# Stick-breaking weights by sigmoids and a running product along the keys, in a hybrid attention layer on eight cores

## The chip, the cores and the metric

The kernel runs on the 8 cores of one Trainium2 chip. Each core computes 128 of the 1024 rows of the output, plus two rows before its own that the causal convolution of the second half needs, and no data passes between cores. The time is device microseconds of the slowest core. Before the change it is 443.52 us (median of 3 runs, 443.38 to 443.65).

## The reference, cut to what matters

One layer: RMSNorm, one combined projection, differential attention (the softmax family, called d below), stick-breaking attention (called s below), gates, an output projection, and a gated feed-forward block (FFN) with a causal convolution. The change is in the stick-breaking part alone, 8 heads of 64 columns:

```python
def stick_breaking_attention(q, k, v):
    """A[t,s] = beta[t,s] * prod_{s<j<t}(1-beta[t,j]), s < t."""
    ...
        z = jnp.einsum('bqhd,bkhd->bhqk', qb, kb).astype(jnp.float32) * scale
        causal = kpos[None, :] < qpos[:, None]
        log_beta = jax.nn.log_sigmoid(z)
        log_keep = jnp.where(causal, jax.nn.log_sigmoid(-z), 0.0)
        after = lax.cumsum(log_keep, axis=3, reverse=True) - log_keep
        w = jnp.where(causal, jnp.exp(log_beta + after), 0.0)
        outs.append(jnp.einsum('bhqk,bkhd->bqhd', w, vb.astype(jnp.float32)))
```

## The kernel before, in words

Every core rotates the sequence so that its own 128 rows stand last; Q = 130 is these rows and the two halo rows, 1024 keys are 8 tiles of 128. Products that need more precision than one pass are split: a tile is written as a high part and a low part (hi on ScalarE, lo on VectorE), and three products are added. ScalarE is ACT, VectorE is DVE, GpSimd is POOL, TensorE is PE, and SP is the queue that issues nearly all DMAs.

The weights are 122 slots of 128x1024, used in the order of `SLOTS`. The first 24 slots (keys K, values V and queries Q of both families) pass through four raw buffers RA, so slot n waits until slot n-4 has been used; SP issues them in order. From slot 24 on (gates, diff_out, sb_out, out, FFN) twelve more buffers RBW are there, once all values are done. The raw weights of K and V are split by ACT and DVE (`hi`, line 706, `lo`, line 938) before PE uses them.

One list of steps, `steps`, fixes the order on every engine: each engine walks through it and runs its own share of each step, waiting on semaphores. `project` (line 437) puts the projection of a slot in one or more parts, and between the parts it puts steps of the attention from a `fill` list. So PE always has a projection between two steps of a chain on other engines. `ev` steps read a projection's bank of PSUM; three banks take turns from the third stick-breaking key slot on, and a projection waits (`wait_bank`, line 413) until its bank was read.

Stick-breaking before (`sb`, lines 825, 1124, 1304 and 1520): 32 tiles, 4 pairs of heads by 8 tiles of keys, from the last key to the first. A tile holds keys on partitions and the 2x130 queries of two heads as 260 columns. PE makes z (3 products), ACT and DVE the softplus of z by Exp and Ln, DVE splits it in hi and lo, PE adds its sums over later keys by two triangular matrices (`suffix` with 2 products, and `prefix`, 2 products that complete the tile's sum for the next one, not after a pair's last tile), DVE forms the argument, ACT takes Exp twice, POOL subtracts to get the low part, and PE multiplies with the values (2 products). `subln` is the norm of the other family's result (square on ACT, sums over a matrix of ones on PE, line 1516), `sub_y` its scaling on DVE.

Of the kernel before, what the change touches and what calls it, by code (L numbers as in the profile page):

```python
# [19 lines left out]
P = 128  # L20
# [29 lines left out]
PACK = [("sb_mask", 2 * Q), ("pad", KT), ("real", KT), ("keep", 1), ("g_ffn", KT), ("g_sub", 1),  # L50
# [15 lines left out]
def weight_slots():  # L66
# [23 lines left out]
    one("Q", "s", 0)  # L90
    k_blocks("s", 2, 3)
    one("Q", "s", 1)
    k_blocks("s", 3, 4)
    one("Q", "s", 2)
# [62 lines left out]
def build(nc, t, out):  # L157
# [8 lines left out]
    with ctx:  # L166
# [7 lines left out]
        suffix = sbuf(ctx, "suffix", [P, P], f32r)  # L174
        prefix = sbuf(ctx, "prefix", [P, P], f32r)
# [5 lines left out]
        sb_mask = col["sb_mask"].rearrange("p (j q) -> p j q", j=2)  # L181
# [39 lines left out]

        three = ExitStack()
        QD = sbuf(three, "QD", [P, NH, 2, Q], f32r)
        QZ = sbuf(three, "QZ", [P, 2, NH, HROWS], f32r)
        BT = sbuf(three, "BT", [P, NH, WIN])
        BTH = sbuf(three, "BTH", [HROWS, 2, WIN])
        RB = sbuf(three, "RB", [P, S])
# [7 lines left out]
        QB = sbuf(three, "QB", [P, NPAIR, 2, 2 * Q], f32r)  # L235
        ZC = sbuf(three, "ZC", [P, 4, 2 * Q])
        AB = sbuf(three, "AB", [P, 2, 2 * Q])
        WF = sbuf(three, "WF", [P, 3, 2 * Q])
        WX = sbuf(three, "WX", [P, 3, 2, 2 * Q], f32r)
        YT = sbuf(three, "YT", [P, 2, Q])  # L240
        SPR = sbuf(three, "SPR", [P, 4, 2, 2 * Q], f32r)
        SU = sbuf(three, "SU", [P, 2, NH * Q])
# [7 lines left out]
        tri = sbuf(two, "tri", [P, P])  # L250
# [43 lines left out]
        s_mem, s_tri = sem("st_memsets"), sem("st_triangles")  # L294
# [5 lines left out]
        s_bt, s_z, s_re = sem("st_bias"), sem("st_zeros"), sem("st_real_rstd")  # L300
        p_mm, k_hi = sem("pr_products"), sem("pr_keys_hi")
        p_evd, p_evv = sem("pr_read"), sem("pr_values_read")
        q_hi, q_lo, q_ls = sem("q_hi"), sem("q_diff_lo"), sem("q_sb_lo")
# [7 lines left out]
        b_z, b_zc, b_zm, b_ab = sem("b_z"), sem("b_z_copied"), sem("b_z_masked"), sem("b_abs")  # L311
        b_e, b_ln, b_sp = sem("b_exp"), sem("b_ln"), sem("b_softplus")
        b_sh, b_sl, b_ti = sem("b_sp_hi"), sem("b_sp_lo"), sem("b_suffix")
        b_ar, b_wh, b_we, b_wl = sem("b_arg"), sem("b_weight_hi"), sem("b_weight"), sem("b_weight_lo")
# [157 lines left out]
        def diff_pair(u):  # L472
            i = 3 * u
            return [[("score", i, 0)], [], [("turn", i)], [("score", i + 1, 0), ("score", i + 1, 1)], [], [],
                    [("turn", i + 1)], [], [("av", i + 1)], [("score", i + 2, 0), ("score", i + 2, 1)], [], [],
                    [("turn", i + 2)], [], [("av", i + 2)] + ([("zero_q",)] if u else [])]

        NT = NPAIR * KT
        tiles = [(p, j) for p in range(NPAIR) for j in reversed(range(KT))]
# [23 lines left out]
        project_to(at["K", "s"][2])  # L503

        order = [("sb", s) for s in range(-4, NT + 2)]
        beside = [[x] for x in order[:16]] + [order[16:18], order[18:20], order[20:21], order[21:22]]
        beside[1].insert(0, ("subln",))
        for h in range(NH):
            beside[3 + h // 2].append(("sub_y", h))
        project_to(at["V", "s"][-1] + 1, beside)  # L510
        read_late()
        del order[:22]
        main = [[x] for x in order]
        slots_left = FIRST_HELD - n

        steps_left, done = len(main) - 2, 0
        for i in range(slots_left):
            upto = steps_left * (i + 1) // slots_left
            todo, done = main[done:upto], upto
            project_to(n + 1, [sum(todo, [])])  # L520
        project_to(n + 2, main[done:])
        steps.append(("y_last",))
# [22 lines left out]
        stream(("ev", late.pop()))  # L545
        stream(("ev", NG - 3))
# [1256 lines left out]
```

## Time and profile before

| | |
|---|---|
| median of 3 runs | 443.52 us |
| profiled execution, its own time | 443.7 us |
| its span on the slowest core (core 1), first to last instruction | 441.7 us |
| spans of the eight cores | 438.8 to 441.7 us |
| PE's share of the chain that ended last | 89% |
| PE busy | 428.4 us, 97% |
| DVE busy | 273.2 us, 62% |
| ACT busy | 220.9 us, 50% |
| POOL busy | 38.6 us, 9% |

The span and what lies around it (2.0 us) make the profiled time. Busy time of PE is modelled from pipelined starts, so the distance from one start to the next is the better price of a matmul. In the chain of waits, times are already such distances.

### The profile page before, as it was taken

Reading aid. Unit: us, or ns where it says so; the run is one execution under the profiler, and the core shown is the slowest. Engines: PE = TensorE matmul, PEld = TensorE weight load, DVE = VectorE, ACT = ScalarE, POOL = GpSimd, SP = SyncE. Lnnn points to the kernel's source line nnn. Section 1 sums busy time; section 2 is a strip of 40 time slices with the busy share of each in tenths; the row PEclk is TensorE's granted clock in tenths of the full one; section 3 lists DMA queues with packets and bytes.
Section 4 is the critical chain, followed back from the end, with each engine's and each line's share of the span. In section 5 each row is a group of like instructions: output and inputs, shape, how many; then the busy total and the mean of one; then the engine's idle time right before and its main releaser. Section 6 shows DMA issues by size and latency. Waiting matters only on the chain.

```text
span 441.7 us, 7774 instructions; the slowest of 8 cores (438.8 to 441.7 us)
## 1 busy us (share of the span) xinstructions
PE 428.4 (97%) x2974; PEld 388.6 (88%) x2974; DVE 273.2 (62%) x597; ACT 220.9 (50%) x444; POOL 38.6 (9%) x58
## 2 busy tenths in 40 slices
PE   7999999999999999999999989999999999999993
PEld 6789997799977899887999989999999988888992
DVE  2695714574124634345888887873483887777784
ACT  3883422323232332355576656553295776666564
POOL 1005000100000010002222222230000000000001
PEclk9999999999999999999999999999999999999998
DMA  7993030222101100202130079998799999999701
GB/s 223 278 296 114 1 111 33 96 92 100 49 0 49 47 2 1 95 1 96 49 145 1 1 217 316 330 368 244 250 288 334 298 341 319 331 307 332 256 0 49
DMA packets 21477, 71.34 MB, mean 162 GB/s; under 512 B 2424, under 2 KB 3868, under 8 KB 21440
## 3 DMA queue, kind: packets, MB, share of 16 engines
q1 hardware_dynamic: 21152, 70.32, 49.1%
q10 hardware_dynamic: 288, 0.52, 0.4%
q8 instruction: 24, 0.39, 0.4%
q14 instruction: 13, 0.11, 0.1%
HBM read 70.31 MB, written 0.52 MB: 160 GB/s over the span
## 4 chain that ended last, share of the span: by engine, by line
PE 89%; DVE 4%; DMA 3%; ACT 2%; issue 1%; SPq 0%; POOL 0%; DVEq 0%; ACTq 0%
PE PS L1391 13%; PE PS L1410 10%; PE PS L1377 10%; PE PS L1436 9%; PE PS L1617 8%; PE PS L1637 7%; PE PS L1674 5%; PE PS L1348 4%; PE PS L1596 3%; PE PS L1478 3%; PE PS L1567 2%; DMA XT<-in_xt 2%; PE PS L1548 2%; PE PS L1581 2%; PE PS L1509 2%; PE PS L1425 2%
## 5 line engine op out<-in xcount | busy, mean ns | idle before, releaser
L1391 PE MATMUL PS<-HT,WA 128*128 128x512 f32 x288 | 70.5, 397 | 0.0
L1391 PEld LDWEIGHTS PS<-HT,WA 128*128 128x128 f32 x288 | 52.9, 188 | 12.7 <-issue 0.7
L1377 PE MATMUL PS<-WA,HT 128*128 128x256 f32 x384 | 47.9, 282 | 0.0
L1410 PE MATMUL PS<-WA,HT 128*128 128x256 f32 x384 | 47.4, 283 | 0.0
L1410 PEld LDWEIGHTS PS<-WA,HT 128*128 128x128 f32 x384 | 46.0, 188 | 0.9 <-issue 0.8
L1377 PEld LDWEIGHTS PS<-WA,HT 128*128 128x128 f32 x384 | 46.4, 188 | 0.4 <-issue 0.4
L1617 PEld LDWEIGHTS PS<-H,RBW 128*128 128x128 f32 x288 | 34.9, 190 | 1.4
L711 ACT ACTIVATE WA<-RA 128x1024 fp32r<-128x1024 f32 x23 | 24.2, 1051 | 23.5 <-DMA RA<-in_weights 12.8
L1617 PE MATMUL PS<-H,RBW 128*128 128x130 f32 x288 | 35.2, 275 | 0.0
L1308 POOL TENSOR_TENSOR WX<-WF,WX 128x260 fp32r<-128x260 f32 x32 | 25.1, 785 | 109.3 <-ACT WF L842 109.3
L940 DVE TENSOR_TENSOR WA<-RA,WA 128x1024 fp32r<-128x1024 f32 x23 | 28.0, 1219 | 4.3 <-ACT WA L711 4.1
L1436 PE MATMUL PS<-HQ,RA 128*128 128x130 f32 x256 | 30.6, 274 | 0.0
L1436 PEld LDWEIGHTS PS<-HQ,RA 128*128 128x128 f32 x256 | 29.7, 190 | 0.1
L1058 DVE CUSTOM_DVE_ANT_1 PS<-PS,packed 128x768 f32<-128x768 f32 (+1 forms) x10 | 9.6, 965 | 31.1 <-PE PS L1478 16.9
L787 ACT ACTIVATE PR<-PS,nmax 128x1024 f32<-128x1024 f32 (+1 forms) x10 | 11.2, 1116 | 32.4 <-DVE nmax L1061 26.8
L1348 PE MATMUL PS<-HT,WA 128*128 128x512 f32 x96 | 23.4, 399 | 2.5 <-ACT WA L693 1.5
L1348 PEld LDWEIGHTS PS<-HT,WA 128*128 128x128 f32 x96 | 17.7, 187 | 7.9 <-ACT HT L689 2.1
L1637 PE MATMUL PS<-WA,HX 128*128 128x512 f32 (+1 forms) x90 | 22.4, 390 | 0.0
L831 ACT ACTIVATE ZC<-PS,rr 128x260 f32<-128x260 f32 x24 | 11.4, 477 | 21.2 <-PE PS L1567 14.0
L940 DVE TENSOR_TENSOR WA<-RBW,WA 128x1024 fp32r<-128x1024 f32 x18 | 21.9, 1217 | 0.0
L1147 DVE TENSOR_TENSOR WF<-ZC,PS 128x260 f32<-128x260 f32 x32 | 13.5, 421 | 11.4 <-PE PS L1534 11.2
L1674 PE MATMUL PS<-WA,GH 128*128 128x512 f32 x78 | 20.3, 400 | 0.0
(175 smaller groups left out, 785.8 us busy)
## 6 DMA issues: line engine op xcount, KB each, us to landing
RBW<-in_weights SPq DMA_DIRECT2D x72, 512.0 KB, 8.8
RA<-in_weights SPq DMA_DIRECT2D x48, 512.0 KB, 6.3
XT<-in_xt SPq DMA_DIRECT2D x7, 512.0 KB, 13.0
RA<-in_weights SPq DMA_DIRECT2D x4, 256.0 KB, 8.7
XO<-in_xt SPq DMA_DIRECT2D x1, 520.0 KB, 13.4
BT<-in_rel_win SPq DMA_DIRECT2D x1, 512.0 KB
GF<-in_norm_final_g SPq DMA_DIRECT2D x1, 512.0 KB, 8.2
XT<-in_xt ACTq DMA_DIRECT2D x1, 256.0 KB, 6.8
```

Source lines behind the costliest of these rows:

```text
L711: act.activation(pair(n)[:, 0, :], raw(n), ACT.Copy).then_inc(w_hi, 1)
L940: dve.tensor_tensor(pair(n)[:, 1, :], raw(n), pair(n)[:, 0, :].bitcast(f32), ALU.subtract).then_inc(w_lo, 1)
L1147: dve.tensor_tensor(WF[:, s % 3, :], ZC[:, s % 4, :], bank(6, 2 * Q), ALU.subtract).then_inc(b_ar, 1)
L1308: pool.tensor_tensor(WX[:, x % 3, 1, :], WF[:, x % 3, :], WX[:, x % 3, 0, :].bitcast(f32), ALU.subtract).then_inc(b_wl, 1)
L1348: last = pe.matmul(bank(groups[2 * n + c][4]), w[:, i, k, :], HT[:, j, k, c * 512:(c + 1) * 512], start=k == 0 and i == j, stop=k == KT - ...
L1377: last = pe.matmul(PS[:, groups[g][4], part % 2 * 256:(part % 2 + 1) * 256], HT[:, j, 4 * kh + k, part * P:(part + 1) * P], w[:, i, k, :], ...
L1391: last = pe.matmul(bank(groups[g][4]), w[:, i, k, :], HT[:, j, k, c * 512:(c + 1) * 512], start=k == 0 and i == j, stop=k == KT - 1 and i ...
L1410: last = pe.matmul(PS[:, groups[g][4], x * 256:(x + 1) * 256], HT[:, j, 4 * kh + k, kt * P:(kt + 1) * P], w[:, i, k, :], start=kh == 0 and ...
L1436: last = pe.matmul(bank(groups[g][4], Q), w[:, k, :], HQ[:, k, :], start=k == 0, stop=k == KT - 1)
L1617: last = pe.matmul(bank(2 * (f % 2), Q), w[:, k, :], H2[:, k, :], start=k == 0, stop=k == KT - 1)
L1637: last = pe.matmul(bank(2 * (g % 2) + 1, width), HX[:, a, k, :], w[:, b, x, :], start=k == 0 and a == b, stop=k == KT - 1 and a == 1)
L1674: last = pe.matmul(bank(4 + c), GH[:, f % 4, a, :], w[:, b, c * 512:(c + 1) * 512], start=f == 0 and a == b, stop=f == NF - 1 and a == 1)
```

## The change

The scores are laid out the other way: queries on partitions, keys along the free axis, 1024 columns for one head, as the differential family has them. ACT takes two sigmoids, `BETA` of z and `KEEP` of -z. DVE runs a product along the keys from the last to the first (`tensor_tensor_scan` on a reversed view), in two halves of 512, the last half first; the second half starts from the first half's end. POOL multiplies `BETA` with the product that lies one key later. PE then transposes the weights by tiles (`wt`), ACT and DVE write their high and low parts, and PE multiplies with the values (`wav`). The two halo rows of four heads are gathered in 36 partitions as one item, so there are 10 items: per group of four heads one halo item and four heads. The softplus, the triangular matrices and `zero_q` go away. The keys are now scaled by `RB` on DVE before they are split (before, only those of the d family were). The slots of the queries stand one place earlier, the step `subln` is split in `subln` and `norm`, and the steps are placed by a written list.

The core of the diff:

```diff
     k_blocks("s", 0, 2)
     v_halves("s", 0)
     one("Q", "s", 0)
+    one("Q", "s", 1)
     k_blocks("s", 2, 3)
-    one("Q", "s", 1)
+    one("Q", "s", 2)
     k_blocks("s", 3, 4)
-    one("Q", "s", 2)
     one("Q", "s", 3)
     v_halves("s", 1)
...
+        project_to(at["K", "s"][2], [[("subln",)]])
...
+        project_to(FIRST_HELD + 2, [many(*x.split()) for x in (
+            "norm0 z0 sig0", "scan0 sub_y0 sub_y1", "z1 sig1 sub_y2 sub_y3", "scan1", "wt0 sig2", "scan2", "wt1", "",
+            "wav0 y0 wt2", "", "wav1 y1 z2 sig3", "scan3 sig4", "scan4", "wt3", "z3 sig5", "wav2 y2 wt4 scan5", "",
+            "wav3 y3 z4 sig6", "wt5 scan6 sig7", "scan7", "", "wt6", "", "", "wav4 y4 wt7", "", "", "wav5 y5 z5 sig8",
+            "scan8 sig9", "scan9", "", "wt8", "", "wav6 y6 wt9", "")])
...
 @block.scalar
                     if kind == "K":
                         act.wait_ge(p_mm, g + 1)
-                        if fam == "d":
-                            act.wait_ge(p_sc, 2 * i + part + 1)
-                        else:
+                        act.wait_ge(p_sc, 2 * i + part + 1 + (2 * NH if fam == "s" else 0))
+                        if fam == "s":
...
+                def sig(x):
+                    rows, g, _, b = sb_item(x)
+                    act.wait_ge(b_m, g + 1)
+                    if x >= 2:
+                        act.wait_ge(b_w, 2 * (x - 1))
+                        act.wait_ge(b_tr, 2 * (x - 1))
+                    for c in (1, 0):
+                        at, got = slice(512 * c, 512 * c + 512), PS[0:rows, b + c, :]
+                        act.activation(KEEP[0:rows, x % 2, at], got, ACT.Sigmoid, scale=-1.0).then_inc(b_kp, 1)
+                        act.activation(BETA[0:rows, x % 2, at], got, ACT.Sigmoid).then_inc(b_be, 1)
...
 @block.vector
+                        x = i if fam == "d" else NH + i
+                        dve.wait_ge(q_hi, x + 1)
+                        dve.tensor_tensor(QD[:, i, 1, :], QF[:, i % 2, :], QD[:, i, 0, :].bitcast(f32),
+                                          ALU.subtract).then_inc(q_lo, 1)
+                        dve.wait_ge(q_lo, 2 * x + 1)
+                        for r in range(2):
+                            rows, c = slice(64 * r, 64 * r + 64), MAP * r + HALO * (i % 2)
+                            last = dve.tensor_copy(QZ[rows, :, i, c:c + HALO],
+                                                   QD[rows, i, :, 0:HALO].bitcast(f32))
+                        last.then_inc(q_lo, 1)
...
+                def scan(x):
+                    rows = sb_item(x)[0]
+                    for c in (1, 0):
+                        dve.wait_ge(b_kp, 2 * x + 2 - c)
+                        keep = KEEP[0:rows, x % 2, 512 * c:512 * c + 512][:, ::-1]
+                        later = 1.0
+                        if c == 0:
+                            dve.wait_ge(b_sc, 2 * x + 1)
+                            later = KEEP[0:rows, x % 2, 512:513]
+                        dve.tensor_tensor_scan(keep, keep, ones[0:rows, 0:1].to_broadcast((rows, 512)), later,
+                                               ALU.mult, ALU.mult).then_inc(b_sc, 1)
...
 @block.gpsimd
+                def scan(x):
+                    ...
+                        w = BETA[0:rows, x % 2, 512 * c:512 * c + 512]
+                        pool.tensor_tensor(w, w, KEEP[0:rows, x % 2, 512 * c + 1:512 * c + 513],
+                                           ALU.mult).then_inc(b_w, 1)
...
 @block.tensor
-                def sb(s):
...
+                def z(g):
+                    u, r = divmod(g, 3)
+                    if r == 0:
+                        pe.wait_ge(q_lo, 2 * (NH + 2 * u + 2))
...
+                    pairs = (2 * u, 2 * u + 1) if r == 0 else (2 * u + r - 1,)
+                    for c in range(2):
+                        for p in pairs:
+                            for a, b in ((0, 0), (1, 0), (0, 1)):
+                                for x in range(2 if r else 1):
+                                    at = slice(64 * x, 64 * x + 64)
+                                    keys = KB[p][:, b, c * 512:(c + 1) * 512]
+                                    q, keys = (QD[at, p, a, HALO:Q], keys[at]) if r else (QZ[:, a, p, :], keys)
+                                    last = pe.matmul(PS[0:P if r else HROWS, 4 + 2 * x + c, :], q, keys,
+                                                     start=p == pairs[0] and a == b, stop=p == pairs[-1] and b == 1)
...
+                def wt(x):
+                    rows, _, h, b = sb_item(x)
...
+                    for j in reversed(range(KT)):
+                        if j % 4 == 3:
+                            pe.wait_ge(b_w, 2 * x + 2 - j // 4)
...
+                def wav(h):
+                    p, r = divmod(h, 2)
+                    pe.wait_ge(b_hc, h + 1)
+                    pe.wait_ge(*read(last_group("V", "s", p // 2)))
+                    if h:
+                        pe.wait_ge(b_y, h)
+                    for j in reversed(range(KT)):
+                        if j % 4 == 3:
+                            pe.wait_ge(b_wl, 2 * h + 2 - j // 4)
+                        last = pe.matmul(bank(3, 2 * Q), VS[p // 2][:, j, p % 2, 2 * r * 64:(2 * r + 2) * 64],
+                                         WX[:, j, :, :].rearrange("p a q -> p (a q)"),
+                                         start=j == KT - 1, stop=j == 0)
+                    last.then_inc(b_av, 1)
```

How the instructions move. First PE around the first scores; L1567 and L1537 are the scores z, L1391 and L1382 the keys' projection, L1436 and L1427 that of queries and gates, L1516 and L1507 the sums of the norm. Before:

```order
L1436 MATMUL PS<-HQ,RA 128x130 x8
L1391 MATMUL PS<-HT,WA 128x512 x12
L1567 MATMUL PS<-QB,K0 128x260 x3
L1391 MATMUL PS<-HT,WA 128x512 x12
L1516 MATMUL PS<-SU,ones 128x260 x2
L1567 MATMUL PS<-QB,K0 128x260 x3
L1391 MATMUL PS<-HT,WA 128x512 x12
L1567 MATMUL PS<-QB,K0 128x260 x3
L1391 MATMUL PS<-HT,WA 128x512 x12
L1567 MATMUL PS<-QB,K0 128x260 x3
L1436 MATMUL PS<-HQ,RA 128x130 x8
```

With the change:

```order
L1427 MATMUL PS<-HQ,RA 128x130 x16
L1382 MATMUL PS<-HT,WA 128x512 x12
L1507 MATMUL PS<-SU,ones 128x260 x2
L1537 MATMUL PS<-K0,QZ 36x512 x3
L1537 MATMUL PS<-K1,QZ 36x512 x3
L1537 MATMUL PS<-K0,QZ 36x512 x3
L1537 MATMUL PS<-K1,QZ 36x512 x3
L1382 MATMUL PS<-HT,WA 128x512 x24
L1537 MATMUL PS<-K0,QD 128x512 x12
L1382 MATMUL PS<-HT,WA 128x512 x12
L1427 MATMUL PS<-HQ,RA 128x130 x8
L1553 MATMUL PS<-ident,BETA 128x36 x8
```

The second query slot now stands before the third key slot; scores come in pieces of 12 matmuls of 512 columns instead of 3 of 260, the halo item's first, and L1553 are the transposes of the weights.

Then ACT at the same place. L711 and L701 are `hi`, the high part of a weight slot (raw_loaded names the raw buffer that it waits for); L777 and L762 are the high parts of the queries, L816 and L800 the square of `subln`, L768 and L755 the values. Before:

```order
L711 ACTIVATE WA<-RA 128x1024 [waits pr_products,raw_loaded3]
L768 ACTIVATE VS0<-PS,rr 128x4x64 [waits d_out,pr_products]
L768 ACTIVATE VS0<-PS,rr 128x4x64
L777 ACTIVATE QB<-QF 64x130 [waits st_zeros,pr_read]
L777 ACTIVATE QB<-QF 64x130
L816 ACTIVATE SU<-Y 128x520 [waits d_y]
```

With the change:

```order
L755 ACTIVATE VS0<-PS,rr 128x4x64 [waits d_out,pr_products]
L755 ACTIVATE VS0<-PS,rr 128x4x64
L800 ACTIVATE SU<-Y 128x520 [waits d_y]
L701 ACTIVATE WA<-RA 128x1024 [waits pr_products,raw_loaded0]
L762 ACTIVATE QD<-QF 128x130 [waits d_max,pr_read] x2
L806 ACTIVATE SU<-PS,eps 128x260 [waits sub_sum]
L806 ACTIVATE SU<-PS,eps 128x260
L809 ACTIVATE SU<-SU 128x520 [waits sub_root]
L810 ACT_TABLE_LOAD
L821 ACTIVATE KEEP<-PS 36x512 [waits b_masked]
```

The `hi` of the fourth key slot waited for raw buffer 3 and stood before the last values; it now waits for raw buffer 0 and stands behind them, ahead of the high parts of the first two query slots.

Last DVE at the end of the values and the first gates. L1002 and L998 are the low parts of the values (which frees their bank), L1042 and L1031 read a gate's bank, L1120 is the scan, L1127 the halo's low part, L1109 the mask on z. Before:

```order
L1155 SCALAR_TENSOR_TENSOR AB<-ZC,AB 128x260 [waits b_ln]
L1160 CAST SPR<-AB 128x260 [waits b_suffix,b_softplus]
L1162 TENSOR_TENSOR SPR<-AB,SPR 128x260 [waits b_sp_hi]
L1002 SCALAR_TENSOR_TENSOR VS1<-PS,rr,VS1 128x4x64 [waits pr_values_hi]
L1002 SCALAR_TENSOR_TENSOR VS1<-PS,rr,VS1 128x4x64
L1042 TENSOR_TENSOR GD<-PS,RBQ 128x130 [waits pr_products]
L1140 TENSOR_SCALAR AB<-ZC 128x260 [waits b_sp_lo,b_z_copied]
L1147 TENSOR_TENSOR WF<-ZC,PS 128x260 [waits b_av,b_suffix]
```

With the change:

```order
L1109 TENSOR_TENSOR PS<-PS,packed 128x2x256 [waits b_z]
L998 SCALAR_TENSOR_TENSOR VS1<-PS,rr,VS1 128x4x64 [waits pr_values_hi]
L998 SCALAR_TENSOR_TENSOR VS1<-PS,rr,VS1 128x4x64
L1127 TENSOR_TENSOR WH<-PS,WH 128x64 [waits b_halo_hi]
L1120 SCALAR_TENSOR_TENSOR KEEP<-KEEP,ones 128x512 [waits b_keep]
L1120 SCALAR_TENSOR_TENSOR KEEP<-KEEP,ones 128x512 [waits b_products,b_keep]
L1031 TENSOR_TENSOR GD<-PS,RBQ 128x130 [waits pr_products]
L1120 SCALAR_TENSOR_TENSOR KEEP<-KEEP,ones 128x512 [waits b_keep]
L1120 SCALAR_TENSOR_TENSOR KEEP<-KEEP,ones 128x512 [waits b_products,b_keep]
L1031 TENSOR_TENSOR GD<-PS,RBQ 128x130 [waits pr_products] x2
```

Between the last values and the first gates there now stand two scans of 512 columns instead of single steps of 260 columns, two more before the next two gates, and the low parts of the last values stand behind a mask.

## Rows read from the trace of the kernel before

**Rows 1.** Busy time by stretch; columns: stretch, us, PE, PEld, DVE, ACT, POOL, PEclk, DMA

```profile
180.00:200.00 20.00, 19.20 (x109) 16.36 (x108) 10.13 (x26) 8.65 (x19) 0.00 (x0) 1.00 0.16 53
200.00:220.00 20.00, 19.11 (x120) 16.61 (x118) 14.45 (x36) 12.03 (x30) 4.88 (x5) 1.00 0.22 79
260.00:280.00 20.00, 18.85 (x165) 18.83 (x165) 15.23 (x48) 11.26 (x31) 4.47 (x6) 1.00 1.00 308
```

**Rows 2.** Chain of waits around the stick-breaking stretch: start us, us, what

```profile
177.37 2.85 PE PS L1377 x24
...
181.26 0.83 ACT VS L768 x2
182.12 0.88 DVE VS L1002 x2
...
186.19 2.80 PE PS L1391 x12
188.99 0.88 PE PS L1516 x4
...
198.36 4.54 DMA RA<-in_weights
...
264.90 1.79 PE PS L1436 x16
...
307.28 7.17 PE PS L1581 x64
```

**Rows 3.** PE in order of time, one stick-breaking step: start us, us, instruction

```profile
210.45 0.40 PE L1525 MATMUL PS<-SPR,prefix 128*128 128x260 f32 x2
210.68 0.40 PE L1534 MATMUL PS<-SPR,suffix 128*128 128x260 f32 x2
210.93 0.40 PE L1548 MATMUL PS<-WX,VS 128*128 128x260 f32 x2
211.16 0.52 PE L1567 MATMUL PS<-QB,K 128*128 128x260 f32 x3
```

**Rows 4.** Chain of waits, scores and transposes of the d family

```profile
125.43 2.78 PE PS L1478 x12
...
133.82 0.61 PE PS L1498 x8
...
137.41 1.59 PE PS L1478 x12
...
147.59 0.87 PE PS L1498 x8
```

**Rows 5.** ACT groups by form: count, busy us, mean ns of one, idle before

```profile
L711 ACT ACTIVATE WA<-RA 128x1024 fp32r<-128x1024 f32 x23 | 24.2, 1051 | 23.5 <-DMA RA<-in_weights 12.8 <-PE PS L1410 3.4 <-PE PS L1391 2.7
...
L754 ACT ACTIVATE K<-PS 128x512 fp32r<-128x512 f32 x16 | 9.4, 592 | 14.7 <-DVE PS L1012 13.2 <-PE PS L1391 1.6
...
L773 ACT ACTIVATE QD<-QF 128x130 fp32r<-128x130 f32 x4 | 1.2, 304 | 2.3 <-DVE QF L1019 2.3
```

**Rows 6.** DVE groups by form

```profile
L940 DVE TENSOR_TENSOR WA<-RA,WA 128x1024 fp32r<-128x1024 f32 x23 | 28.0, 1219 | 4.3 <-ACT WA L711 4.1
...
L1012 DVE TENSOR_TENSOR PS<-PS,RB 128x512 f32<-128x512 f32 x8 | 5.5, 691 | 0.0
...
L1029 DVE CAST QZ<-QD 64x4 fp32r<-64x4 f32 x8 | 1.3, 164 | 0.2
```

**Rows 7.** POOL group, the one product of 512 columns

```profile
L1302 POOL TENSOR_TENSOR X1S<-ZR,GF 128x512 f32<-128x512 f32 x1 | 1.3, 1266 | 136.5 <-DVE ZR L1244 136.5
```

**Rows 8.** DVE in order of time, one cast twice

```profile
254.96 0.30 DVE L1160 CAST SPR<-AB 128x260 fp32r<-128x260 f32 x1
...
259.13 0.72 DVE L1160 CAST SPR<-AB 128x260 fp32r<-128x260 f32 x1
```

**Rows 9.** Busy time by stretch at the end of the span, columns as in Rows 1

```profile
435.00:436.00 1.00, 0.42 (x2) 0.00 (x0) 1.00 (x2) 0.41 (x1) 0.00 (x0) 1.00 0.00 0
...
439.00:440.00 1.00, 0.00 (x0) 0.00 (x0) 0.00 (x0) 0.00 (x0) 0.00 (x0) 0.59 0.74 279
```

More of the change, by code:

```diff
@@ L502, in build, with many @@
         project_to(at["Q", "s"][0], diff_pair(1))
[L503 to L522, printed above, removed]
+        project_to(at["K", "s"][2], [[("subln",)]])
+        def many(*names):
+            return [(x.rstrip("0123456789"), int(x.lstrip("abcdefghijklmnopqrstuvwxyz_"))) for x in names]
+        project_to(FIRST_HELD + 2, [many(*x.split()) for x in (
[4 rows of a table added]
         def stream(*more):
@@ L607, in halo_cols, with sb_item, sb_halo @@
             return PS[:, 4:6, 0:4 * HROWS].rearrange("p a (k c) -> p a k c", k=4)[:, :, :, c:c + 2 * HALO]
-        def z_read(x):
-            def masked(y):
-                return tiles[y][1] >= KT - 2
-            return b_zm if masked(x) else b_zc, sum(1 for y in range(x + 1) if masked(y) == masked(x))
+        def sb_item(x):
+            u, r = divmod(x, 5)
+            if r == 0:
+                return HROWS, 3 * u, None, 4
+            return P, 3 * u + 1 + (r - 1) // 2, 4 * u + r - 1, 4 + 2 * ((r - 1) % 2)
+        def sb_halo():
+            return PS[:, 3, :].rearrange("p (k r c) -> p k r c", k=KT, r=2)[:, :, :, 0:2 * HALO]
         def so_banks(i):
@@ L728, in _ @@
                 square(KT - 1)
-                act.wait_ge(s_tri, 1)
-                act.activation(suffix[:, :], tri[:, :], ACT.Copy).then_inc(s_tri, 1)
-                act.activation(prefix[:, :], tri[:, :], ACT.Copy, scale=-1.0, bias=1.0).then_inc(s_tri, 1)
                 def scales():
+                    act.wait_ge(s_mem, 6)
                     for c in range(2):
@@ L817, in subln, with norm @@
                                    ACT.Square).then_inc(n_sq, 1)
+                def norm(_):
                     act.wait_ge(n_ss, 1)
@@ new lines, in wt @@
+                def wt(x):
+                    rows, _, h, b = sb_item(x)
+                    if h is None:
+                        if x:
+                            pe.wait_ge(b_y, NPAIR)
+                        else:
+                            pe.wait_ge(*read(max(g for g in range(NG) if groups[g][4] == 3)))
+                    for j in reversed(range(KT)):
+                        if j % 4 == 3:
+                            pe.wait_ge(b_w, 2 * x + 2 - j // 4)
+                        w = BETA[0:rows, x % 2, j * P:(j + 1) * P]
+                        o = PS[:, 3, j * 64:j * 64 + rows] if h is None else PS[:, b + j // 4, j % 4 * P:(j % 4 + 1) * P]
+                        last = pe.transpose(o, w, ident[0:rows, 0:rows])
+                        if j % 4 == 0:
+                            last.then_inc(b_tr, 1)
```

323 lines of the change are left out of this document (125 added, 198 removed).

## Prediction, written before the changed kernel was run

> **What bounds the kernel now.** The page gives PE 97% of the span, and the chain of waits is PE for 89% of it, so the first view is the busy time by stretch. From 20 to 420 us PE is full in every stretch of 20 us but three [rows 1], and all three lie in the stick-breaking part: 20.00 - 19.20, 20.00 - 19.11 and 20.00 - 18.85 leave 2.84 us of waits. The second view, the chain, bounds that part. It runs from 177.37 + 2.85 = 180.22 us, the end of the first values, to 307.28 us, the start of sb_out: 127.06 us [rows 2]. Both kernels do the same projections in it: 4 queries, 16 gates and 4 diff_out at 1.79 us, 8 parts of keys at 2.80, 8 of values at 2.85, and the norm's sums at 0.88 [rows 2], together 43.0 + 22.4 + 22.8 + 0.9 = 89.0 us. What is left, 127.1 - 89.0 - 2.8 = 35.3 us, is PE's time for stick-breaking. ACT and DVE are busy 12 to 15 of 20 us there [rows 1], and their work counts only where PE stands still for it.
>
> **What PE loses and gains.** From start to start a prefix takes 0.23 us, a suffix 0.25 and a product with the values 0.23 [rows 3], about 0.12 for each matmul of 260 columns. A tile has 3 + 2 + 2 + 2 of them; 32 tiles, less 4 prefixes, have 280, or 33.6 us. The 1.7 us to the 35.3 are seams between some 124 short pieces. Every new piece on PE has a row of its own form. The scores are those of the d family: 2.78 us for a halo item of 12 matmuls and 1.59 for a pair of heads [rows 4], and 2 x 2.78 + 4 x 1.59 = 11.9 us. Transposes take 0.87 us for a head and 0.61 for a halo item [rows 4], and 8 x 0.87 + 2 x 0.61 = 8.2 us. The 64 products with the values keep their shape, 64 x 0.12 = 7.7 us. That is 27.8 us; with some 40 pieces I allow 0.5 us of seams, 28.3. PE's own work falls by 35.3 - 28.3 = 7.0 us, and the 2.84 us of waits belong to steps that go away. So 9.8 us are to be had, and the question is which new waits take from it.
>
> **First wait: the query slots.** The second query slot now stands ahead of the third keys, so the fourth keys move one slot back and take the raw buffer of the first query slot. Their DMA starts when that projection ends, 180.22 + 1.79 = 182.01 us. A DMA of this kind needed 4.54 us to land [rows 2], hence 186.55. ACT works in order, and its `hi` of these keys stands ahead of the high parts of the first two queries; before, the chain had this `hi` start at the end of the values. From there: `hi` 1.05, high part of the first query 0.30 [rows 5]; on DVE its low part, which I price like the 0.30 of that pass of 130 columns, and two small copies, 2 x 0.16; the low half of the keys, 1.22 [rows 6]; then the second query with four passes, reading, high, low at 0.30 each and the copies at 0.33. That is 186.55 + 1.05 + 0.30 + 0.63 + 1.22 + 1.23 = 190.98, and with some 0.3 for hand-overs 191.25. PE has two queries, a part of keys and the norm ahead of the halo scores and is there at 180.22 + 3.58 + 2.80 + 0.88 = 187.48. The wait is 3.8 us. Everything behind it on PE moves along; the other chains only gain slack by it. Its bounds: nothing, if the DMA lands in time, and 4.5 if ACT needs longer.
>
> **Second and third wait: the first gates.** Three banks take turns, so the third gate needs the bank of the last two value tiles read, and the fourth that of the first gate. ACT reads the values behind the four sigmoids of a head, which wait for the mask behind the scores z4. From the end of z4: mask 0.69 [rows 6], four sigmoids, high parts 0.83, low parts 0.88 [rows 2], 0.2 for hand-overs. No row shows a sigmoid of 512 columns; a copy of that size is 0.59 [rows 5], a DVE pass 0.69 [rows 6]; I take 0.65, and the sum is 5.2 us. PE needs two gates and the halo's transposes, 1.79 + 0.61 + 1.79 = 4.2, and waits 1.0. The first gate's read then stands behind the halo's low part (0.2) and two scans: 5.0 + 0.2 + 2T + 0.3 + 0.2 after z4, against 5.2 + 1.79 for PE, so the wait is 2T - 1.3.
>
> T, the scan of 512 columns, has no row. Below it is bounded by an ordinary pass, 0.69; from 512 to 1024 columns a pass grows by 1.22 - 0.69 = 0.53 [rows 6], so if every column, because it needs the one before, takes twice as long, T = 0.69 + 0.53 = 1.22. That is the row with the added streaming, and I take it, since the product does need the column before; the wait is 1.15 us, at 0.69 nearly none.
>
> By the Trainium skill (DVE: opcode table, instruction layouts, handler registers and perf-mode slots, section 6, Feedback) the built-in scan runs at half throughput. No run here shows it yet; by it the sum would stay as it is at T = 1.22.
>
> **What is hidden.** The scaling of the keys adds 8 DVE passes of 0.69 us [rows 6], half of them beside the d family, where PE never waits. Behind such a pass ACT's copy of the keys waits, and behind that the evacuation of transposes; one pass on that way costs 0 to 0.69, and I take 0. DVE has 20 scans, 16 subtractions and the masks instead of 160 passes of 260 columns. POOL's 20 products at about 1.27 [rows 7], one after the other behind each scan, end before their transposes, since wt6 is moved back by the waits above. The second half of the last values is another `hi` behind a DMA (4.54 us after the third query), and the second head's scan stands behind it; counted the same way it is ready 1.4 us before PE needs it. Table loads of ACT change places, under the halo scores and behind no PE step.
>
> Sum: 7.0 + 2.84 - 3.8 - 1.0 - 1.15 = 3.9 us. FFN is not touched, and its transfers start when buffers come free, so it moves along. The profiled execution took 443.7 us, 0.2 above the median; the forecast is 443.7 - 3.9 - 0.2 = 439.6 us.
>
> **Rivals.**
>
> *The first wait does not come.* If the keys' weights land some 4 us earlier, or the queries' copies overtake them, 3.8 more is gained: 435.8. Against it: the raw buffer is free only when the first query projection is done, and every engine is in order. 13%.
>
> *The stall cools PE.* The granted clock is 1.00 in all rows of the stretch, but after the last matmul (435.42) it falls: the row of 439 to 440 has 0.59, a mix of 2.4 and 1.2 GHz, so it fell at about 439.2, 3.8 us later [rows 9]. The first wait would be a standstill of that order. At half clock the halo scores alone would take 2.78 more: 442.4. By the Trainium skill (TensorE: Matmul & The Clock Gate, Part 1) an idle engine is gated to half clock until it has been busy again; the trace agrees with the fall, and no row shows the way back. Against it: 3.8 is an estimate on the edge. 15%.
>
> *The scan is the bound, and the kernel is slower.* DVE and POOL passes stretch each other: a cast of 0.30 takes 0.72 beside POOL's subtraction [rows 8], and a scan has two operands and runs beside POOL's products, which are as long as it is. With T = 2.2 the fourth gate waits 2 x 2.2 - 1.3 = 3.1, the fifth, behind two more scans and a gate's read, about 2T - 2.4 = 2.0, the tenth gate behind the scan of the last pair about 1.1, and the first product with the values 0.3: 6.5 instead of 1.15, 445.0 us. It decides at the place of the first gates, from T of about 2.0 on. Against it: the longest stretch in the row is 0.42. 9%.
>
> *Given back later.* The DMA engines are busy all the time at 260 to 280 us [rows 1]; if in FFN PE has to wait for weights, the gain ends there: 443.5. Against it: SP issues these transfers when PE frees a buffer, and PE waits for none of them now. 8%.
>
> **How the numbers follow.** The forecast has 55%. Its own range is 438.5 (T = 0.69, 1.05 less, a little more seam) to 441.0. The range of 8 in 10 reaches to the first rival below, and above over the cooled clock to no change: 435.8 to 443.6. It leaves out the slow scan and tails. 0.2%, about what can be told from no change here, is 0.9 us: faster is below 442.6. That takes the forecast, the first rival and most of the second, less what I may have missed: 0.78. The fourth rival and the rest of the second give 0.12 for the same, and the slow scan with other added waits 0.10.
>
> **What would show it.** PE should have one wait of some 3.8 us ahead of the first halo scores, released by DVE's small copies, with ACT idle for a weight DMA shortly before; some 2 us in all at the third and fourth gate, released by DVE; the scores, transposes and value products at 11.9, 8.2 and 7.7 us; sb_out starting 3.9 us earlier, at 303.4; from there the same times as before. The forecast is wrong in its sum if PE's work does not fall by 7 us, in its waits if PE stands at other places (transposes waiting for POOL above all), and in its last step if sb_out starts earlier and the end does not.

## The result: slower by 0.4%, not faster by 0.9%

The changed kernel takes 446.51 us (median of 20 executions, 442.64 to 466.25) against 443.89 us for the kernel before (20 executions). The ratio is 1.0039, with a 95% interval of 1.0025 to 1.0053: a little slower, where 439.6 us, some 0.9% faster, had been forecast, and outside the range (435.8 to 443.6). Some executions of every kernel are disturbed, at a lower clock on some cores; the ratios leave them out, and the median of the 15 undisturbed ones here is 445.71 us.

The profiled execution took 443.59 us, 2.1 us below that median, so it shows less of the loss than most. Its slowest core, core 5, answers to [rows 1] like this (columns: stretch, its length, then busy us of PE, PE's weight loads, DVE, ACT and POOL, then PE's granted clock, DMA share, GB/s):

```profile
180.00:200.00 20.00, 17.55 (x84) 12.30 (x83) 9.04 (x18) 6.86 (x12) 2.47 (x2) 0.91 0.24 79
...
260.00:280.00 20.00, 16.63 (x144) 16.26 (x145) 13.29 (x20) 3.14 (x6) 4.73 (x6) 1.00 1.00 312
280.00:300.00 20.00, 18.35 (x159) 17.47 (x158) 13.71 (x20) 6.20 (x12) 4.73 (x6) 1.00 0.98 340
```

PE stands still for 2.45, 3.37 and 1.65 us in these three. In [rows 1] it was 0.80 and 1.15 us in the first two; in the third, before the change, PE was never idle:

```profile
280.00:300.00 20.00, 20.00 (x176) 19.89 (x175) 14.47 (x42) 11.39 (x29) 5.95 (x8) 1.00 0.97 345
```

DVE and ACT are less busy than before. The first stretch has a clock of 0.91. The waits of PE on this core from 170 to 320 us (who waited, for whom; us in total, times, longest):

```profile
PE PS L1427 <- DVE GD L1031: 3.4, 2, 1.7
PE PS L1537 <- DVE QZ L1023: 2.5, 1, 2.5
PE PS L1427 <- DVE TD L1027: 1.6, 1, 1.6
PE PS L1566 <- POOL WX L1299: 0.9, 1, 0.9
```

The first three stand on all eight cores, at 2.3 to 2.6 for the halo scores (L1537) and 3.4 and 1.6 or 1.7 for gates (L1427); the fourth on this core alone. The halo scores wait as forecast, for DVE's small copies; the gates wait twice for the read of an earlier gate (L1031) and once for that of a diff_out (L1027).

One measure serves for all that follows: the stretch on each core from the start of the first query projection to the start of sb_out. Before, it is 125.9 to 126.0 us on five cores and 126.9 to 127.2 on the other three, the slowest one (127.1) among them. After, it is 126.2 to 126.6 on six cores, 128.1 on core 0 and 129.1 on core 5. From sb_out on nothing changed: on the slowest core the span runs on for 441.7 - 307.28 = 134.4 us before [rows 2] and 441.8 - 307.33 = 134.5 after.

### The first wait, and the clock behind it

The chain of waits on core 5 (start, us, what):

```profile
180.04 3.31 DMA RA<-in_weights
...
183.37 0.02 ACT WA L701
...
184.34 0.31 ACT QD L762
...
185.37 1.23 DVE WA L936
...
186.83 0.32 ACT QD L762
...
187.68 0.18 DVE QZ L1023
...
187.90 4.52 PE PS L1537 x12
192.42 5.46 PE PS L1382 x24
```

It is the chain of the forecast, step by step; only the DMA lands in 3.31 us instead of 4.54. But the scores behind it take 4.52 us, where a halo item of this shape took 2.78 [rows 4]. The granted clock shows why. Here is core 0 (same columns as in the stretches above):

```profile
187.00:188.00 1.00, 0.29 (x2) 0.17 (x3) 0.61 (x3) 0.97 (x3) 0.00 (x0) 1.00 0.03 12
188.00:189.00 1.00, 1.00 (x6) 0.51 (x5) 0.00 (x0) 0.98 (x2) 0.00 (x0) 0.95 0.07 16
...
190.00:191.00 1.00, 1.00 (x3) 0.36 (x2) 0.00 (x0) 0.00 (x0) 0.00 (x0) 0.50 0.00 0
...
192.00:193.00 1.00, 1.00 (x5) 0.79 (x4) 0.42 (x1) 0.42 (x1) 0.00 (x0) 0.84 0.00 0
```

PE is back at work at 187.7 us, and at the end of the next microsecond its granted clock falls to 0.50, the level of 1.2 GHz: three matmuls in a microsecond instead of six. In the fourth microsecond after that it rises again. On core 5 the clock falls as soon as the scores begin, at 187.9 us:

```profile
188.00:189.00 1.00, 1.00 (x3) 0.45 (x4) 0.00 (x0) 0.98 (x2) 0.00 (x0) 0.50 0.06 16
```

In this execution it happens on cores 0 and 5 alone; the other six waited as long and kept 1.00. Before, no core's clock falls between 4 and 434 us.

The time is that of the slowest core, so a loss that strikes other cores each time costs more than its mean. In the 15 executions of the changed kernel behind the ratio the mean over all cores' spans is 440.8 us, the mean of the slowest core 443.8; for the kernel before, in 35 such executions beside the experiments, 439.9 and 441.6. The mean core lost 0.9 us, the slowest 2.2. Of the 120 spans 13 have a mean clock of 0.990 or less, and these average 444.7 us; before, none of 280 has.

### The gates

The chain on core 5 further on:

```profile
255.38 0.71 DVE PS L1109
...
258.04 0.87 ACT VS L755 x2
258.93 0.88 DVE VS L998 x2
...
259.94 1.14 DVE KEEP L1120
...
261.18 2.20 DVE KEEP L1120
263.38 0.18 DVE GD L1031
263.56 2.08 DVE KEEP L1120
...
265.73 2.20 DVE KEEP L1120
267.93 0.20 DVE GD L1031
...
268.26 5.61 PE PS L1427 x48
```

L1109 is the mask behind the scores z4, L755 and L998 read the last values, and L1120 is the scan. The first scan takes 1.14 us from where it comes into the chain (1.24 in all), the next three 2.1 to 2.2. POOL's products (L1285) on the same core, in the timeline (last in brackets: the idle time before, and who ended it):

```profile
261.20 1.09 POOL L1285 TENSOR_TENSOR BETA<-BETA,KEEP 128x512 f32<-128x512 f32 x1 [8.00 <-DVE KEEP L1120]
263.45 1.09 POOL L1285 TENSOR_TENSOR BETA<-BETA,KEEP 128x512 f32<-128x512 f32 x1 [1.16 <-DVE KEEP L1120]
265.76 1.09 POOL L1285 TENSOR_TENSOR BETA<-BETA,KEEP 128x512 f32<-128x512 f32 x1 [1.21 <-issue]
```

Each product starts 0.02 to 0.03 us after the scan beside it, or while DVE reads a gate and is just about to scan, and lasts 1.09 us; that scan is longer by about as much, 2.20 - 1.24 = 0.96. The first has no product beside it. It is the scan that pays, though it has started first; the product is no longer for it.

Before the change the cast of [rows 8] that took 0.72 us at 259.13 instead of 0.30 stood beside this pass of POOL, which had begun 0.27 us earlier:

```profile
258.86 0.84 POOL L1308 TENSOR_TENSOR WX<-WF,WX 128x260 fp32r<-128x260 f32 x1 [1.74 <-ACT WF L842]
```

### The profile page after: what moved, and what is told of

Read it like the earlier page. It is cut to its first block, busy times and chain, and to the rows that moved or that the text cites. A ratio compares the mean times of both kernels' runs of the same rounds, so it can differ in the third digit from the quotient of the medians.

```text
span 441.8 us, 7365 instructions; the slowest of 8 cores (438.3 to 441.8 us)
## 1 busy us (share of the span) xinstructions
PE 424.9 (96%) x2910; PEld 380.3 (86%) x2910; DVE 264.7 (60%) x485; ACT 192.9 (44%) x344; POOL 35.5 (8%) x52
## 4 chain that ended last, share of the span: by engine, by line
PE 80%; DVE 8%; DMA 5%; ACT 2%; issue 2%; SPq 1%; POOL 1%; DVEq 0%; POOLq 0%; ACTq 0%
PE PS L1382 12%; PE PS L1368 10%; PE PS L1401 10%; PE PS L1617 8%; PE PS L1427 7%; PE PS L1637 7%; PE PS L1674 5%; DVE KEEP L1120 4%; PE PS L1596 3%; PE PS L1537 3%; DMA XT<-in_xt 3%; PE PS L1469 3%; PE PS L1339 2%; DMA RA<-in_weights 2%; PE PS L1566 2%; PE PS L1500 2%
## 5 line engine op out<-in xcount | busy, mean ns | idle before, releaser
L1382 PE MATMUL PS<-HT,WA 128*128 128x512 f32 x288 | 69.0, 394 | 0.0
L1382 PEld LDWEIGHTS PS<-HT,WA 128*128 128x128 f32 x288 | 53.2, 188 | 12.3 <-issue 1.1
L1368 PE MATMUL PS<-WA,HT 128*128 128x256 f32 x384 | 48.3, 284 | 0.0
L1401 PE MATMUL PS<-WA,HT 128*128 128x256 f32 x384 | 48.0, 285 | 0.0
L1368 PEld LDWEIGHTS PS<-WA,HT 128*128 128x128 f32 x384 | 46.8, 191 | 1.0 <-issue 0.7
L1401 PEld LDWEIGHTS PS<-WA,HT 128*128 128x128 f32 x384 | 46.6, 192 | 0.9 <-issue 0.8
L1120 DVE TENSOR_TENSOR_SCAN KEEP<-KEEP,ones 128x512 f32<-128x512 f32 (+1 forms) x20 | 35.9, 1796 | 2.7 <-ACT KEEP L821 1.5
L1427 PE MATMUL PS<-HQ,RA 128*128 128x130 f32 x256 | 31.0, 276 | 1.8 <-DVE GD L1031 1.7
L701 ACT ACTIVATE WA<-RA 128x1024 fp32r<-128x1024 f32 x23 | 24.2, 1052 | 18.0 <-DMA RA<-in_weights 12.3
L1427 PEld LDWEIGHTS PS<-HQ,RA 128*128 128x128 f32 x256 | 29.8, 190 | 2.6 <-issue 2.4
L1285 POOL TENSOR_TENSOR BETA<-BETA,KEEP 128x512 f32<-128x512 f32 (+1 forms) x20 | 23.0, 1150 | 79.4 <-DVE KEEP L1120 75.4
L741 ACT ACTIVATE K<-PS 128x512 fp32r<-128x512 f32 x16 | 9.6, 599 | 35.2 <-issue 17.1
L821 ACT ACTIVATE KEEP<-PS 128x512 f32<-128x512 f32 (+1 forms) x20 | 12.3, 614 | 27.8 <-DVE PS L1109 20.1
L1339 PE MATMUL PS<-HT,WA 128*128 128x512 f32 x96 | 22.9, 394 | 0.7 <-DVE HT L920 0.6
```

The lines of the kernel that those rows point to most:

```text
L701: act.activation(pair(n)[:, 0, :], raw(n), ACT.Copy).then_inc(w_hi, 1)
L1120: dve.tensor_tensor_scan(keep, keep, ones[0:rows, 0:1].to_broadcast((rows, 512)), later, ALU.mult, ALU.mult).then_inc(b_sc, 1)
L1285: pool.tensor_tensor(w, w, KEEP[0:rows, x % 2, 512 * c + 1:512 * c + 513], ALU.mult).then_inc(b_w, 1)
L1339: last = pe.matmul(bank(groups[2 * n + c][4]), w[:, i, k, :], HT[:, j, k, c * 512:(c + 1) * 512], start=k == 0 and i == j, stop=k == KT - ...
L1368: last = pe.matmul(PS[:, groups[g][4], part % 2 * 256:(part % 2 + 1) * 256], HT[:, j, 4 * kh + k, part * P:(part + 1) * P], w[:, i, k, :], ...
L1382: last = pe.matmul(bank(groups[g][4]), w[:, i, k, :], HT[:, j, k, c * 512:(c + 1) * 512], start=k == 0 and i == j, stop=k == KT - 1 and i ...
```

## The experiments

Theory A: the change does free PE's time, and loses it to the first wait, to the reads of the gates behind scans that POOL stretches, and to the clock. Its rivals stand with each run. The edits to the order of steps use a small helper, `behind(one, other)`, which puts one step behind another in `steps`.

### One: the fourth keys' weights out of the queries' way

```diff
+        behind(("hi", 20), ("ev", 29))
+        behind(("lo", 20), ("hi", 20))
```

> The high and low parts of the fourth keys' weights are taken out of the way of the first two queries' copies; nothing else moves. Theory A (waits, and a clock that falls behind the first of them): the wait of 2.3 to 2.6 us ahead of the first halo scores goes on every core, no core has a stretch at half clock right behind it, the cores with a mean clock of 0.993 or less become fewer, and the slowest core gains the wait and the lost clock: 440.5 to 442, 0.993 to 0.996 of the kernel before. Theory B (the clock falls for a reason of its own, such as the load of the whole chip): the wait goes, as many cores as after the change are at 0.993 or less, and the time is about 443.5. Theory C (the gain is given back later): sb_out starts 2.4 us earlier and the end does not move, 446.

It rests on one time, 440.99 us, which gives no interval. The same edit once more:

> The edit of the first run once more, since that run left one undisturbed time: the first wait alone taken away, the three at the gates left. The stretch from the first query to sb_out was 123.75 us on its undisturbed cores, 2.6 below that of the changed kernel. Theory A: 440.5 to 441.5, 0.992 to 0.995. Theory B (the clock falls for a reason of its own): 443.5.

Measured: 439.79 us, 0.9908 [0.9894, 0.9921], below the expected range. The first wait is gone on every core (the waits of PE from 170 to 320 us, on its slowest core):

```profile
PE PS L1435 <- DVE GD L1039: 3.4, 2, 1.7
PE PS L1435 <- DVE TD L1035: 1.7, 1, 1.7
```

The stretch is 123.8 to 123.9 us on all eight cores, 2.5 below that of the cores of the changed kernel that kept their clock, and the spans lie between 436.0 and 438.0. No core has half clock there, and from sb_out on it is 134.5 to 134.7 us as before, so nothing is given back later. The kernel gains 1.0039 - 0.9908, or 5.8 us, by taking away a wait of 2.5. So the wait cost the slowest core 3.3 us more than its own length. The mean over all cores' spans falls from 440.8 to 436.7 us, by 4.1, and the slowest core stands 1.2 us above that mean instead of 3.0: about half of the 3.3 is lost on the mean core, the other half is the distance of the slowest from it.

### Two: TensorE busy in the first wait

```diff
-                    for c in range(2):
+                    for c in (0, 1) * 4:
                         last = pe.matmul(bank(6 + c, 2 * Q), ones[:, :], SU[:, 0, c * 2 * Q:(c + 1) * 2 * Q],
```

> The matmuls of the sub-norm's sums are done four times over ahead of the first halo scores, so that TensorE works for some 2.1 us of the 2.4 us in which it stood still; the result is the same and no later step can start earlier. Theory A: the halo scores start at the same time as after the change (within 0.3 us), no core has half clock behind them, and the slowest core loses only what the clock cost: 443 to 444, 0.998 to 1.001 of the kernel before against 1.004 after the change. Theory B (the clock falls for a reason of its own): as many cores with a stretch at half clock, and 446 as after the change.

One time, 442.9 us, without an interval; no verdict can rest on it. The profile of that execution has the stretch at 126.4 to 126.7 us on seven cores, the value of the cores that kept their clock after the change, at 127.4 on core 7, where 0.8 us of wait remain, and no half clock on any. Run five puts the same question with the gates' waits away.

### Three: the gates read ahead of the scans

```diff
+        behind(("ev", 40), ("wt", 5))
+        behind(("scan", 7), ("ev", 42))
+        behind(("wt", 6), ("ev", 43))
+        behind(("scan", 9), ("ev", 52))
```

> DVE reads the gates out of their banks ahead of the scans that now stand before these reads, and the transposes of the first head behind them come one gate later; the scans are as long as they were. Theory A: the three waits of 1.7 us at the gates fall to 0.5 us or less in all, sb_out starts some 4.5 us earlier, and the first wait with its half clock stays: 441 to 442.5, 0.993 to 0.997. Rival (the scans' latency only moves on to the transposes and the products with the values, which then wait for POOL and DVE): new waits of 3 us or more on TensorE, and 444.5 or more.

Measured: 438.92 us, 0.9893 [0.9879, 0.9907], below the expected range. The gates' waits are gone altogether, and nothing took their place; the only wait left on the slowest core (core 7) is

```profile
PE PS L1547 <- DVE QZ L1033: 3.8, 1, 3.8
```

The stretch is 121.0 to 121.3 us on the four cores with the usual 2.3 to 2.6 us of first wait and the full clock, and 122.5 to 122.8 on the others: three with a stretch at half clock and core 7, whose wait is 3.8. So the three waits cost 126.3 - 121.2 = 5.1 us, and half clock costs 1.5. The time gains more than that, 1.0039 - 0.9893 or 6.5 us; where the rest comes from is not shown. Core 7 with the longest wait kept 1.00; core 1, with 2.3, did not:

```profile
188.00:190.00 2.00, 1.11 (x5) 0.59 (x6) 0.62 (x3) 1.95 (x5) 0.00 (x0) 1.00 0.14 57
190.00:192.00 2.00, 2.00 (x7) 0.83 (x5) 0.00 (x0) 0.83 (x1) 0.00 (x0) 0.55 0.04 8
192.00:194.00 2.00, 2.00 (x7) 1.37 (x6) 0.42 (x1) 0.34 (x1) 0.00 (x0) 0.60 0.00 0
```

### Four: no products on POOL

```diff
                 def scan(x):
-                    rows = sb_item(x)[0]
...
-                        pool.tensor_tensor(w, w, KEEP[0:rows, x % 2, 512 * c + 1:512 * c + 513],
-                                           ALU.mult).then_inc(b_w, 1)
+                    return
```

> Left out: POOL's products of the second sigmoid with the running product, so that the weights are the sigmoids alone; who waited for a product waits for its scan. Theory A (a scan beside POOL's product stands still for about as long as the product takes): every scan of 512 columns takes 1.22 to 1.28 us, against 1.24 and 2.2 in turn, and by the 2T - 1.3 of the prediction the waits at the gates fall from 5.1 to some 1.5 us; with the first wait as it is 441.5 to 443. Rival (the second scan of an item is slow by itself, since it starts from a column in memory instead of from a constant): 1.24 and 2.2 in turn as before, the waits at the gates at 5 us, and about 445.5.

Without the products the output is no longer the layer's; the run is there for its times alone. Measured: 440.82 us, 0.9935 [0.9912, 0.9959], a little below the expected range. The groups of the scan on DVE, first after the change, then here (count, busy us, mean ns of one):

```profile
L1120 DVE TENSOR_TENSOR_SCAN KEEP<-KEEP,ones 128x512 f32<-128x512 f32 x16 | 29.1, 1818 | 1.9 <-ACT KEEP L821 0.9
```

```profile
L1120 DVE TENSOR_TENSOR_SCAN KEEP<-KEEP,ones 128x512 f32<-128x512 f32 x16 | 20.0, 1251 | 1.9 <-ACT KEEP L821 0.9
```

Every scan takes 1.25 us, also the second of an item, which starts from a column in memory. So that rival falls: the stretching is POOL's. The waits at the gates fall to a single one of 0.8 us on every core, and the stretch to 121.6 on the cores at full clock. The slowest core is core 1, and it answers a question of its own. Its two waits, and the chain behind the first:

```profile
PE PS L1530 <- DVE QZ L1023: 3.7, 1, 3.7
PE PS L1420 <- DVE GD L1031: 0.8, 1, 0.8
```

```profile
182.95 4.58 DMA RA<-in_weights
...
192.07 5.33 PE PS L1530 x12
```

With a DMA of 4.58 us the first wait is 3.7, which is the forecast's 3.8 at 4.54. The seven other cores land theirs in 3.1 to 3.3 and wait 2.3 to 2.5. Core 1 has the half clock too, twice as long as the others, and its span is 3.5 us longer than that of the next core. Five of the eight cores have half clock in this profile.

### Five: TensorE busy, and the gates read ahead

> Reads of the gates ahead of the scans, and the sub-norm's sums done four times over in the first wait. Set beside the reads alone (0.9893; three of eight cores with some 3.4 us of half clock behind the wait) only the clock differs. Theory A: no core has half clock behind the halo scores, which start at the same time; the undisturbed cores stay at their 121.2 us from the first query to sb_out, and the time is 437.5 to 438.3, 0.986 to 0.988. Theory B (the clock falls for a reason of its own): two to four cores with half clock in the profile, 0.9893 again.

Measured: 437.39 us, 0.9863 [0.9841, 0.9886]. No core has half clock in the first wait or behind it. Core 1 again (same columns):

```profile
188.00:190.00 2.00, 2.00 (x11) 1.22 (x10) 0.56 (x3) 1.00 (x3) 0.00 (x0) 1.00 0.06 16
190.00:192.00 2.00, 2.00 (x11) 1.15 (x10) 0.27 (x1) 1.77 (x2) 0.00 (x0) 1.00 0.00 0
192.00:194.00 2.00, 2.00 (x10) 1.68 (x9) 1.34 (x2) 1.81 (x4) 0.00 (x0) 1.00 0.00 0
```

Seven cores have a stretch of 121.2 to 121.4, the value of run three at full clock, though PE does useless work in most of the wait; core 7, where 1.2 us of wait remain behind that work, has 122.6. The two intervals overlap (0.9841 to 0.9886 and 0.9879 to 0.9907), so the gain in time is likely, not certain. That the half clock needs the standstill is what the profiles show: with the first wait in place (after the change and in runs three, four and six) 14 of 32 cores have half clock at the halo scores, and none of 32 where it is filled or gone (runs one, the second time, two, five and seven).

### Six: the scan reads PSUM

```diff
+                        act.activation(BETA[0:rows, x % 2, at], got, ACT.Sigmoid).then_inc(b_be, 1)
+                        act.activation(got, got, ACT.Sigmoid, scale=-1.0).then_inc(b_kp, 1)
...
+                        left = keep if h is None else PS[0:rows, b + c, :][:, ::-1]
...
-                        dve.tensor_tensor_scan(keep, keep, ones[0:rows, 0:1].to_broadcast((rows, 512)), later,
+                        dve.tensor_tensor_scan(keep, left, ones[0:rows, 0:1].to_broadcast((rows, 512)), later,
```

> For the eight heads ScalarE writes the first sigmoid back over the scores in PSUM, after the second, and the scan reads it there and writes SBUF; the halo's scans and all of POOL's products stay as they are. Theory A (scan and product stand in each other's way over what they read from SBUF): the 16 scans of the heads take 1.22 to 1.35 us each beside the same products, the four of the halo 1.24 and 2.2 as before, the waits at the gates fall from 5.1 to 1 to 2 us although each scan starts 0.5 us later, and the time is 441 to 443 with the first wait as it is. Rival (it is what they write, or POOL's work as such, that holds the scan): 1.24 and 2.2 in turn on the heads too, and 446.

Measured: 439.94 us, 0.9919 [0.9892, 0.9945], below the expected range. The groups of the scan, the second of an item first, and the wait at the gates that is left:

```profile
L1125 DVE TENSOR_TENSOR_SCAN KEEP<-PS,KEEP,ones 128x512 f32<-128x512 f32 x8 | 10.3, 1283 | 0.8
L1125 DVE TENSOR_TENSOR_SCAN KEEP<-PS,ones 128x512 f32<-128x512 f32 x8 | 9.8, 1219 | 2.5 <-ACT PS L826 2.5
L1125 DVE TENSOR_TENSOR_SCAN KEEP<-KEEP,ones 36x512 f32<-36x512 f32 x4 | 6.8, 1705 | 0.9 <-ACT KEEP L822 0.7
```

```profile
PE PS L1432 <- DVE GD L1035: 0.8, 1, 0.8
```

POOL has its 16 products of 1.15 us on the heads as before. The second scan of an item, which runs beside one, takes 1.28 us, the first 1.22; the halo's four, which still read SBUF, take 1.71 on the mean, as after the change. So scan and product stand in each other's way over what they read from SBUF, not over what they write. One thing changes with it: the scan no longer writes over its own input, and no run tells what that alone would do. The Trainium skill (SBUF — State Buffer, Who interferes with whom) says that a DVE instruction with two SBUF inputs contends with a GpSimd instruction that reads SBUF, and that one with at most one SBUF input, outside the 2-port modes, does not; these rows agree, with the broadcast column of ones counted as an input.

### Seven and eight: both waits away, and the scan as well

The edits of runs one and three together:

> Both edits at once: the fourth keys' weights out of the way of the first queries' copies, and the gates read ahead of the scans. Theory A: both gains add; the first wait of 2.3 us or more goes, no core has half clock behind it, sb_out starts at 296.5 to 298 on an average core, the eight cores lie closer together than with the reads alone (432.6 to 437.0 there), and the time is 436 to 437, 0.983 to 0.985 of the kernel before. Rival (the first wait only gave the keys' weights and the scans time that they need, so TensorE stands still later instead): a new wait of 1.5 us or more between 190 and 260 us, and 438.5 to 439.

Measured: 435.11 us, 0.9795 [0.9781, 0.9809], the fastest version with an interval, below both kernels and below the expected range. The view of waits has none for PE from 100 to 320 us (it leaves out what is under 0.15 us), the stretch is 118.5 to 118.7 on all eight cores, and their spans lie within 2.4 us, against 4.4 in run three:

```profile
core 0: 430.6 us, clock 0.995
...
core 3: 433.0 us, clock 0.997
...
core 7: 431.1 us, clock 0.997
```

With the scan reading PSUM besides:

> Both waits away, and besides the heads' scans read the first sigmoid from PSUM, as in the run before. DVE's scans of the heads fall from 28.3 to some 20 us, but TensorE waits for nothing in the stick-breaking part any more. Theory A (a shorter scan is worth only what TensorE waits for it): no gain, within 0.3 us of the run with both waits away (0.9795; stretch from the first query to sb_out 118.5 us), 0.978 to 0.981. Rival (DVE's and POOL's load slows TensorE's reads or the transfers too, or seams on TensorE are short waits for them): the stretch falls by 1 us or more, 0.977 or less.

One time, 433.92 us, and no verdict. The stretch is 118.0 us on all eight cores of its profile, 0.5 below run seven: between what the two theories gave. So 8 us less of scans on DVE are worth half a microsecond of PE's time. From start to start, 0.4 of the 0.5 lies in the projections of queries and gates (36.4 us in run seven, 36.0 here). At one of these gates, on core 2, PE in run seven still stands for 0.13 us, released by DVE's read of an earlier gate, and here it does not; so at least part of the 0.5 is the wait at the gates again.

## Why the prediction failed, step by step

- **PE's own work**: right in kind, a little too large in size. With no waits the stretch is 118.5 us; the forecast had 89.0 + 28.3 = 117.3. From start to start, scores, transposes and products with the values took 12.1, 8.0 and 8.2 us in run seven, together the 28.3 of the forecast with its seams. The projections and the norm's sums took the other 90.2 instead of 89.0: the seams I had not counted lie at their ends. In the trace of before, on core 1, they take 87.4 from start to start, and the matmuls of stick-breaking 36.8 instead of 35.3. Against the slowest core before, 127.1 - 118.5 = 8.6 us were to be had, not 9.8; run seven has them, 8.7 us below the kernel before. (A misreading without effect: ACT and DVE are busy 8.7 to 15.2 of 20 us in [rows 1], not 12 to 15.)
- **First wait**: right in place, chain and releaser. It is 2.2 to 2.6 us where the DMA lands in 3.1 to 3.5, and 3.7 to 3.8 where it takes 4.6; I had used 4.54. The runs with and without it differ by 126.3 - 123.8 = 2.5 and 121.2 - 118.5 = 2.7 us.
- **Waits at the gates: the term of the sum that failed.** I had 1.0 + 1.15 = 2.15 us; they cost 5.1. T = 1.22 was right for a scan by itself (1.25 in run four) and wrong for the kernel, where every second scan of an item, and the first of an item right behind another, runs beside a product of POOL. I had seen that POOL and DVE stretch each other, in [rows 8], and taken the 0.42 us of that row as the most that it could be. That cast had met only part of a POOL pass, the last 0.57 of 0.84 us. The scans lose up to 0.96 us, nearly the whole length of a product, 1.09. My third rival, with T = 2.2, had 3.1 us at the fourth gate, 2.0 at the fifth and 1.1 behind the last pair's scan; the waits measured are 1.7, 1.7 and 1.6 to 1.7 there. So its mechanism was the true one, and its price, 6.5 in place of my 1.15 and beside the 1.0 of the third gate, was a little nearer to 5.1 than mine. The wait of 1.0 at the third gate did not show: from the end of z4 to the last values' read it took 259.81 - 255.36 = 4.45 us instead of 5.2, because the four sigmoids, though each lasts 0.62 us, start 0.48 us apart and take 1.9 instead of 2.6.
- **The clock**: my second rival, at 15%, was true as well. Two things were wrong in it. I asked whether "the stall" cools PE, yes or no, on one core; the profiles show it on two to five cores of eight, different ones each time, and the slowest core sets the time. And I held it against this rival that 3.8 us was on the edge, when 2.3 us were enough on some cores and 3.8 did not do it on another. The Trainium skill (TensorE: Matmul & The Clock Gate, Part 1) has an idle engine gated to half clock; runs two and five agree with it, where PE idles for at most 1.2 us and no core is at half clock behind it. What picks the cores no run here shows.
- **Rivals as alternatives**: I gave one chance to each rival's time. The slow scan and the cooled clock do not exclude each other, and both came. The difference adds up: 1.2 for seams, 5.1 - 2.15 = 3.0 for the gates, less 1.2 for the first wait, make 3.0 us more on a core that keeps its clock; the slowest core loses some 3 us more (run one: 5.8 - 2.5 = 3.3). That is 6, and 445.71 - 439.6 is 6.1. That the 3 us are the clock and late DMAs fits the cores of the profiles (half clock costs 1.5 us, and the late core of run four is 3.9 us longer in the stretch); how they divide is not shown.
- **What was right besides**: the keys' scaling, the length of a sigmoid (0.62 us against 0.65), POOL's products ahead of their transposes (late once, 0.9 us on core 5, behind a DMA of 5.64) and the last values' second half cost nothing on the other cores; the FFN moved along and gave nothing back (134.4 and 134.5 us).

## What to carry to other kernels

When work moves to another engine, price it beside what runs there at the same time: two passes that both read SBUF on DVE and POOL may cost the sum of their lengths, and where a read that frees a bank stands behind them in order, TensorE pays it; putting that read ahead of the long pass was free and took away more of the wait than a shorter pass (nothing left at the gates, against 0.8 us). A standstill of TensorE of some 2 us can cost more than its length, and with eight cores the unlucky one decides, so rows of all cores, not of one, belong to the estimate. Rivals that can come together need a sum, not only a chance each.

## What the runs showed of the hardware that I had not expected

A scan of 512 columns takes 1.25 us alone and 2.20 beside a POOL product of 1.09, though that product covers only half of it; with the scan's data in PSUM it takes 1.22 to 1.28 beside the same products. The clock was at half for some 3.4 us on two to four of eight cores around the end of the same wait of 2.2 to 2.6 us: on some it fell before PE was back at work, on others up to 1.3 us after. One core that had waited 3.8 kept its clock, and another that had waited 3.7 was at half for 6.8 us. And the same 512 KB transfer landed in 3.1 to 3.3 us on seven cores and in 4.58 on the eighth, in one execution.
